# Two sweeps of a bidirectional mLSTM and attention layer run on without the barrier between them, with the second sweep's iteration reordered

### What does this kernel compute?

```python
x = x                                   # (2, 8192, 1024), c: (2, 1024)
hmix = rms_norm(x, g_norm1) * (1 + scale1) + shift1          # adaLN from c @ w_mod
q_a, k_a, v_a, q_m, k_m, v_m, o_m, gates = split(hmix @ w_in)
att = rms_norm(banded_attention(q_a, k_a, v_a, sink), g_attn_out)   # |t-s| <= 128, 8 heads, ALiBi
q_m, k_m = split(silu(centred_dwconv(concat(q_m, k_m))))
h_fwd = mlstm_chunkwise(q_m, k_m, v_m, i_f, f_f)             # 4 heads of 128, chunks of 128
h_bwd = flip(mlstm_chunkwise(flip(q_m), flip(k_m), flip(v_m), flip(i_b), flip(f_b)))
h_m = sigmoid(o_m) * rms_norm(h_fwd + h_bwd, g_mlstm_out)
x = x + gate1 * (concat(att, h_m) @ w_out)
hff = rms_norm(x, g_norm2) * (1 + scale2) + shift2
g, up = split(hff @ w_ffn_in)                                # d_ff 2816
return rms_norm(x + gate2 * ((silu(g) * up) @ w_ffn_out), g_final)
```

### What does the change do?

- There is one list of keys for both sweeps. Engines add to the barrier count and go on; only the DMA queue of SyncE (before it reads back what was stored), the fifth FFN weight load and the first writes into mixT wait for it.
- The last group of four chunks is not stored and loaded again: the second sweep reads q, k, v and weighted k, and the last three forward states, where they lie. The forward state after chunk 15 is not computed.
- w_out is loaded and scaled among the last attention blocks ("wo"); the row of gate1 comes from one product and two matmuls ("dg", "g1") there. The row of gate2 moves into the first group of the FFN. The FFN's w_in lies in eight tiles and is requested at k = 0, 1, 3, 4, 6, 7, 9, 10 behind GpSimd's product, instead of at every even k ahead of it.
- Both readouts are handled at one place on VectorE: five small operations for both denominators, where it was eight; the forward half is written to hf and the backward half is multiplied and added in four operations. GpSimd's addition of the halves is gone; it takes over the decay of the backward state. The output gate is multiplied in before the norm's scale, which ScalarE now applies in four operations ("hs").
- op(k) comes one iteration later, and first in its iteration; E comes ahead of bq, S behind the readouts. The squares go to hm2.
- Buffers are laid out anew.

The diff, cut to its core:

```diff
-NO_PSUM = ("gate", "sq", "rs")
+NO_PSUM = ("cf", "dg", "wo", "endA", "hs", "sq", "rs")
...
+            if S == 15:
+                light += [[], [("dg",)], [("g1",)], [("wo", 0), ("wo", 1)]][i]
...
-    tail = [("kt", 15, 0), ("kt", 15, 1)] + [("kvf", n) for n in range(12, 16)]
+    tail = [[("kt", 15, 0), ("wo", 2)], [("kt", 15, 1), ("wo", 3)]] + [[("kvf", n), ("wo", n - 8)] for n in range(12, 15)]
+    tail += [[("cf", 15), ("wo", 7)]]
+    back = order_b()
     while tail or att:
-        L += att[:2] + tail[:1]
+        L += att[:2] + (tail[0] if tail else [])
         att, tail = att[2:], tail[1:]
-    return L
+    return L + [("endA",)] + back
 
 
 def order_b():
+
     L = []
-    for n in range(NT - 1, -3, -1):
+    for n in range(NT - 1, -4, -1):
+        if n + 3 < NT:
+            L.append(("op", n + 3))
+        if 0 <= n + 2 < NT:
+            L.append(("hs", n + 2))
         if n >= 0:
-            L += [("bq", n), ("E", n), ("S", n)]
-        if n + 2 < NT:
-            L.append(("gate", n + 2))
+            L += [("E", n), ("bq", n)]
         if 0 <= n + 1 < NT:
             L += [("Rf", n + 1), ("Rb", n + 1)]
         if n >= 0:
+            L.append(("S", n))
+        if 0 <= n + 2 < NT:
+            L.append(("hT", n + 2))
+        if n >= 0:
             L.append(("kvb", n))
-        if n + 2 < NT:
-            L.append(("hT", n + 2))
         if 0 <= n + 1 < NT:
             L += [("sq", n + 1), ("rs", n + 1)]
-        if n + 2 < NT:
-            L.append(("op", n + 2))
     return L
...
+            def g1(key):
+                b = open_(ev, key)
+                pe.wait_ge(s_dg, 1)
+                for half in range(2):
+                    ins = pe.matmul(b[:, half, :], lhsT=ones_f, rhs=dg8[:, 4 * half:4 * half + 4, :].rearrange("p a b -> p (a b)"),
+                                    start=True, stop=True)
+                ins.then_inc(s_mm["g1"], 1)
+
+            def endA(key):
+                for kind in A_KINDS:
+                    pe.wait_ge(s_mm[kind], ev.total[kind])
+                pe.sem_inc(s_endA, 1)
 
...
-                b = open_(evb, key)
+                b = open_(ev, key)
                 vg = vgb_ring[(k // 4) % 2]
                 C = cfl_ring[k % 3] if d == 0 else cbb_ring[k % 2]
                 pe.wait_ge(s_rd["S"], k + 1)
                 pe.wait_ge(s_qt, k + 1)
-                if d == 0:
-                    pe.wait_ge(s_cfl[k % 3], 16 * (k // 3 + 1))
+                if d == 0 and k >= 3:
+                    pe.wait_ge(s_cfl[k % 3], 16 * (k // 3))
+                elif d == 0:
+                    pe.wait_ge(s_cast, 16)
                 else:
                     pe.wait_ge(s_cast, 16 + k + 1)
...
             def op(key):
                 k = k_of(key[1])
-                b = open_(evb, key)
+                b = open_(ev, key)
                 pe.wait_ge(s_wout, 8)
                 pe.wait_ge(s_at[k % 3], 16 * (k // 3 + 1))
                 for half in range(2):
                     for kc in range(8):
                         if half == 0 and kc == 4:
                             pe.wait_ge(s_rd["hT"], k + 1)
-                        ins = pe.matmul(b[:, half, :], lhsT=mixT_ring[k % 3][:, kc, :], rhs=Wout[:, kc, half * 512:half * 512 + 512],
+                        ins = pe.matmul(b[:, half, :], lhsT=mixT_ring[k % 3][:, kc, :], rhs=Wout[kc][:, half * 512:half * 512 + 512],
                                         start=(kc == 0), stop=(kc == 7))
                 ins.then_inc(s_mm["op"], 1)
 
-            step = {"bq": bq, "E": E, "S": S_, "Rf": R, "Rb": R, "kvb": kvb, "hT": hT, "op": op}
-            for key in evb.order:
+            step = {"hx": hx, "xt": xt, "v": v, "k": conv, "q": conv, "kt": kt, "kv": kv, "gt": gt, "gc": gc, "kvh": kvh,
+                    "kava": kava, "qa": qa, "o": o, "go": go, "sp": sp_, "sc": sc, "po": po, "aT": aT, "kvf": kvf,
+                    "g1": g1, "endA": endA, "bq": bq, "E": E, "S": S_, "Rf": R, "Rb": R, "kvb": kvb, "hT": hT, "op": op}
+            for key in ev.order:
                 if key[0] in step:
...
+                    if gi == 0 and f == 8:
+                        pe.wait_ge(s_dg, 2)
+                        for h in range(2):
+                            ins = pe.matmul(pairs[2][:, h, :], lhsT=ones_f, rhs=dg2[:, 4 * h:4 * h + 4, :].rearrange("p a b -> p (a b)"),
+                                            start=True, stop=True)
+                        ins.then_inc(s_gm, 1)
...
-                if n >= 2:
-                    act.wait_ge(d_cf[n % 2], 16 * (n // 2))
-                act.copy(out=cfb_ring[n % 2], in_=Cf_ring[n % 2]).then_inc(s_cast, 1)
+                if n >= 3:
+                    act.wait_ge(d_cf[(15 - n) % 3], 16 * (n // 3))
+                act.copy(out=cfl_ring[(15 - n) % 3], in_=Cf_ring[n % 2]).then_inc(s_cast, 1)
...
+            def hs(key):
+
+                k = k_of(key[1])
+                act.wait_ge(s_hn, k + 1)
+                act.wait_ge(s_ars, 32 + 2 * k + 2)
+                if k >= 2:
+                    act.wait_ge(s_mm["hT"], k - 1)
+                for h in range(4):
+                    ins = act.activation(out=hm2_ring[k % 2][:, h * 128:(h + 1) * 128], in_=hg_t[:, h, :], func=AF.Identity,
+                                         scale=hst_ring[k % 2][:, 8 + h:9 + h])
+                ins.then_inc(s_hg, 1)
+
...
             def sq(key):
                 k = k_of(key[1])
-                act.wait_ge(s_hs, k + 1)
-                if k:
-                    act.wait_ge(s_asq, 16 + k)
+                act.wait_ge(s_rd["Rb"], k + 1)
+                if k >= 2:
+                    act.wait_ge(s_mm["hT"], k - 1)
                 for h in range(4):
-                    ins = act.activation(out=jk_t[:, h, :], in_=hf_t[:, h, :], func=AF.Square, accum_out=hst_ring[k % 2][:, h:h + 1])
+                    ins = act.activation(out=hm2_ring[k % 2][:, h * 128:(h + 1) * 128], in_=hf_t[:, h, :], func=AF.Square, accum_out=hst_ring[k % 2][:, h:h + 1])
                 ins.then_inc(s_asq, 1)
...
-            for c in range(8):
-                if c >= 2:
-                    dve.wait_ge(s_gm, c - 1)
-                dve.tensor_scalar(out=dg_ring[c % 2], in0=ident_f, scalar1=modc[:, 16 + c:17 + c], scalar2=None, op0=ALU.mult).then_inc(s_dg, 1)
-            dve.wait_ge(s_gm, 8)
-            dve.tensor_copy(out=g1row.rearrange("p (a b) -> p a b", a=2), in_=pairs[0]).then_inc(s_gr, 1)
-            dve.wait_ge(s_gr, 1)
-
-            def wout_job(kc):
+            def dg(key):
+                dve.wait_ge(s_mm["kt"], 30)
+                dve.wait_ge(d_k[0], 32)
+                dve.tensor_tensor(out=dg8, in0=bc(ident_f.unsqueeze(1), [128, 8, 128]), in1=bc(modc[:, 16:24].unsqueeze(2), [128, 8, 128]),
+                                  op=ALU.mult).then_inc(s_dg, 1)
+
+            def g1(key):
+                dve.wait_ge(s_mm["g1"], 1)
+                dve.wait_ge(s_mm["xt"], 64)
+                dve.tensor_copy(out=g1row.rearrange("p (a b) -> p a b", a=2), in_=pairs[ev.slot[key]]).then_inc(s_rd["g1"], 1)
+
+            def wo(key):
+                kc = key[1]
                 dve.wait_ge(s_xb[kc % 3], 16 * (kc // 3 + 1))
-                dve.scalar_tensor_tensor(out=Wout[:, kc, :], in0=xb_ring[kc % 3], scalar=rs_c[:, kc:kc + 1], in1=g1row, op0=ALU.mult,
+                if kc == 0:
+                    dve.wait_ge(s_rd["g1"], 1)
+                    dve.wait_ge(s_xs, NG)
+                if kc == 4:
+                    dve.wait_ge(s_mm["q"], 12)
+                dve.scalar_tensor_tensor(out=Wout[kc], in0=xb_ring[kc % 3], scalar=rs_c[:, kc:kc + 1], in1=g1row, op0=ALU.mult,
                                          op1=ALU.mult).then_inc(s_wout, 1)
 
+            def endA(key):
+                dve.wait_ge(s_rd["kvf"], 15)
+                dve.wait_ge(s_rd["po"], NT)
+                dve.sem_inc(s_endA, 1)
+
             def S_(key):
-                n = key[1]
-                k = k_of(n)
-                b = singles[evb.slot[key]].rearrange("p (h t) -> p h t", h=4)
+                k = k_of(key[1])
+                b = singles[ev.slot[key]].rearrange("p (h t) -> p h t", h=4)
                 dve.wait_ge(s_rd["E"], k + 1)
                 dve.wait_ge(s_mm["S"], k + 1)
                 if k >= 2:
                     dve.wait_ge(s_mm["Rb"], k - 1)
+                if k == 0:
+                    dve.wait_ge(s_mm["kvf"], 12)
+                    dve.wait_ge(d_v[1], 16)
+                    dve.wait_ge(d_v[2], 16)
                 dve.tensor_tensor(out=PT_ring[k % 2].rearrange("p (g h) t -> p g h t", g=2), in0=bc(b.unsqueeze(1), [128, 2, 4, 128]),
                                   in1=Em_ring[k % 2].rearrange("p (g h) t -> p g h t", g=2), op=ALU.mult).then_inc(s_rd["S"], 1)
-                if k < 2:
-                    for kc in range(4 * k, 4 * k + 4):
-                        wout_job(kc)
-
-            def gate(key):
-                k = k_of(key[1])
```

(248 more changed lines are left out.)

221 lines of the change are left out of this document (91 added, 130 removed).

### What did one profiled run look like?

One profiled execution on the slowest core, in us unless ns is written; L12 is line 12 of the kernel. 1 busy time (PEld: TensorE's weight loads), 2 busy tenths in 40 slices (PEclk: granted clock), 3 DMA queues, 4 the chain that ended last, 5 costly groups with the idle time before them and its releaser, 6 DMA issues.

```text
span 1487.2 us, 26761 instructions; the slowest of 8 cores (1458.8 to 1487.2 us)
## 1 busy us (share of the span) xinstructions
PE 1131.8 (76%) x9308; PEld 830.5 (56%) x9308; DVE 678.1 (46%) x1281; ACT 553.5 (37%) x1081; POOL 544.0 (37%) x469
## 2 busy tenths in 40 slices
PE   0468798989877777743267566638999999999996
PEld 0357676876544545432244333327687687686783
DVE  3357678875645654552355454512232232233221
ACT  1467666765544554542133232202122122121221
POOL 2427667663454352452143233321123122121211
PEclk9979999999988888865577677868999999999999
DMA  9856965413201111124847766563011011010000
GB/s 287 247 164 193 233 198 170 158 62 113 84 19 68 47 65 47 61 84 109 258 119 182 198 162 183 153 143 99 15 44 58 1 58 57 1 58 32 27 30 29
DMA packets 46690, 160.40 MB, mean 108 GB/s; under 512 B 5216, under 2 KB 13792, under 8 KB 43488
## 3 DMA queue, kind: packets, MB, share of 16 engines
q1 hardware_dynamic: 43392, 130.76, 26.2%
q0 software_dynamic: 2592, 23.74, 9.3%
q10 hardware_dynamic: 576, 4.19, 0.9%
HBM read 148.83 MB, written 33.59 MB: 123 GB/s over the span
## 4 chain that ended last, share of the span: by engine, by line
PE 56%; DMA 12%; issue 10%; DVE 9%; ACT 7%; POOL 5%; SPq 1%; DVEq 0%; ACTq 0%; POOLq 0%
PE psum L845 21%; PE psum L861 10%; PE psum L560 6%; PE psum L802 5%; DMA xb<-w_out 3%; PE psum L540 2%; DMA x<-xp 2%; PE psum L543 2%; DMA vgb<-vg_s 2%; DMA gfin<-gfin_b 2%; DVE cv L1233 2%; POOL xs L1633 2%; PE psum L648 2%; DMA m_t<-m 2%; DMA x_s<-xb 1%
## 5 line engine op out<-in xcount | busy, mean ns | idle before, releaser
L845 PE MATMUL psum<-hfT,Wfi 128*128 128x256 bf16 x2816 | 313.1, 274 | 13.7 <-DVE hfT L1554 13.7
L845 PEld LDWEIGHTS psum<-hfT,Wfi 128*128 128x128 bf16 x2816 | 276.0, 98 | 48.0 <-issue 14.0
L1579 DVE TENSOR_TENSOR gu<-psum,sg 128x256 bf16<-128x256 f32 x176 | 73.9, 424 | 211.2 <-ACT sg L1147 209.3
L1633 POOL TENSOR_SCALAR xs<-x,st 128x1024 f16<-128x1024 f32 x55 | 158.9, 2890 | 9.8 <-POOL st L1627 9.8
L1658 POOL TENSOR_TENSOR PA<-Ex,EB 128x1024 bf16<-128x1024 f32 x48 | 114.0, 2383 | 129.5 <-ACT Ex L1009 129.4
L1147 ACT ACTIVATE sg<-psum 128x256 f32<-128x256 f32 x176 | 66.6, 383 | 239.4 <-PE psum L845 238.9
L861 PE MATMUL psum<-Wfo,gu 128*128 128x512 bf16 x704 | 153.3, 379 | 0.0
L560 PE MATMUL psum<-hT,Wk 128*128 128x258 bf16 x1024 | 130.5, 283 | 12.4 <-DVE cv L1236 7.1
L1753 POOL TENSOR_TENSOR x1r<-tt,x1r 128x1024 f32<-128x1024 f32 x16 | 38.5, 2404 | 246.0 <-DVE tt L1596 246.0
L560 PEld LDWEIGHTS psum<-hT,Wk 128*128 128x128 bf16 x1024 | 100.7, 101 | 30.1 <-issue 14.9
L861 PEld LDWEIGHTS psum<-Wfo,gu 128*128 128x128 bf16 x704 | 68.9, 98 | 81.4
(11 more groups left out here) (226 smaller groups left out, 1947.5 us busy)
## 6 DMA issues: line engine op xcount, KB each, us to landing
x<-xp SPq DMA_DIRECT2D x67, 512.0 KB, 5.2
wm<-w_mod SPq DMA_DIRECT2D x32, 512.0 KB, 4.7
Wfi<-w_fi POOLq DMA_DIRECT2D x8, 1408.0 KB, 13.7
xb<-xp SPq DMA_DIRECT2D x16, 512.0 KB, 4.7
x_s<-xb SPq DMA_DIRECT2D x16, 512.0 KB, 4.3
x1r<-x_s SPq DMA_DIRECT2D x16, 512.0 KB, 4.2
out<-oo SPq DMA_DIRECT2D x16, 512.0 KB, 2.9
Wfo<-w_fo POOLq DMA_DIRECT2D x2, 2816.0 KB, 33.4
```

The source lines that it names most:

```text
L845: ins = pe.matmul(banks[m % 4][:, half * 256:(half + 1) * 256], lhsT=Wfi[:, kc, c0:c0 + 128], rhs=hfT_ring[gi % 2][:, kc, :], start=(kc == ...
L1579: dve.tensor_tensor(out=gu[:, f, :], in0=banks[m % 4][:, 256:512], in1=sg_ring[m % 3], op=ALU.mult).then_inc(s_gu, 1)
L1633: pool.tensor_scalar(out=xs_ring[g % 8], in0=x_ring[x_slot[g]], scalar1=st[:, 2:3], scalar2=None, op0=ALU.mult).then_inc(s_xs, 1)
```

### How long did it take before?

| | before |
|---|---|
| time, median of 3 runs | 1488.48 us (1482.54 to 1493.19) |
| profiled execution, its own time | 1488.7 us |
| its span, slowest core | 1487.2 us (cores 1458.8 to 1487.2) |
| busy: PE, DVE, ACT, POOL | 1131.8, 678.1, 553.5, 544.0 us |
| chain that ended last | PE 56%, DMA 12%, issue 10%, DVE 9%, ACT 7%, POOL 5% |
| 0 to 690 us | first sweep |
| 690 to 978 us | second sweep, with what comes ahead of its first chunk |
| 978 to 1487 us | FFN |

### What did the forecast say?

The prediction took latency and a hand-over, not an engine, as the bound. First projection 43 us earlier and 15 periods of 10.8 us end the sweep 94 us earlier; less 5 us, 89 us saved: 1399 us, range 1374 to 1430.

### Faster or slower?

Change in run time: -3.5%.

| | before | after |
|---|---|---|
| time, median | 1488.5 us | 1435.8 us |
| ratio, with 95% interval | | 0.965 [0.9585, 0.9715] |
| profiled execution, its own time | 1488.7 us | 1432.6 us |
| span, slowest core | 1487.2 us (core 5) | 1431.1 us (core 6) |
| first projection, last projection (slowest core) | 756.1, 968.7 us | 719.6, 910.9 us |

The account below looks back on a forecast made before the run.

Parts of the forecast that it names:

- forecast of 89 us: Whole kernel: second sweep ends 94 us earlier, 5 us given back, 89 us saved; faster by over 1%: 0.96.
- The hand-over: Between the sweeps: without the 66 us from barrier to first output projection, that projection starts near 713, 43 us earlier.
- the 5 us it gave back: Deducted for w_out's work on VectorE among attention blocks, two more iterations of lag, and the gate row inside the FFN.
- The steady gap: Second sweep, per chunk: projection and decay matmuls 7.2 us, readout about 1, denominators and hf 1.9: about 10.2 us.
- The faster projections: Second sweep: below 10.2 us per chunk if TensorE's granted clock, 0.70 from 800 to 850, rises as gaps shrink.
- The allowance for the transfers: Second sweep: DMA engines 79% busy at the old pace, so 10.8 us per period; 15 periods end near 875.
- The FFN: Behind the second sweep: the barrier and the wait for the FFN's first loads stay; the gate row moves inside.
- The strongest way to a slower end: FFN weight requests squeeze group and x loads, w_out's scaling holds up attention; iterations stall past 13.5 us; near 1505 us; slower: 0.02.

### Why the forecast of 89 us was wrong

The kernel gained 53 us. By means over the eight cores, the hand-over between the sweeps gave 33 us and the second sweep 25 us, and 4.6 us were lost behind it. The main cause of the gain is thus work taken from behind the hand-over and off the loop of a chunk. The main cause of the shortfall is w_in, the 11.5 MB of FFN weights loaded during the sweep: on DMA engines that were already busy they made iterations wait, and took back nearly half of what the faster loop had saved. With these loads taken out of the sweep it took 143.2 us instead of 178.9.

1. **The hand-over, forecast 43 us, measured 33 us.** The first x addition of the second sweep moved from 759.6 to 726.9 us (mean of the cores). Right in kind, too large by 10 us, of which the forecast had allowed some in the 5 us it gave back. With the barrier alone put back, the first addition came 3.0 us later and the time stayed at 1434.8 us; two runs with one and the same hand-over differed by 3.9 us in that mean, so the barrier's 3 us are not clear of the spread. The saving is not the barrier's: before, the loads of w_out and of two groups were asked for behind it, and the chain held one wait of 24 us for w_out; now w_out is loaded and scaled under the last attention blocks and the last group stays on chip. Part of what is missing was paid there: GpSimd's products of the attention took 2.64 us each instead of 2.40 between 640 us and the end of the first sweep, and the eight scalings of w_out 1.63 us instead of 1.28; that they hold each other up is likely, but no run parts them. Attention ended at 693 us instead of 688 on the slowest cores.

2. **The steady gap, forecast 10.2 us, measured 10.3 us.** The number was right by luck, the reason wrong. The forecast said that each chunk ran as one loop because the projection stood last in its iteration. With the projection put back to its old place and lag, the median gap was 10.39 us against 10.29. With the scores put back ahead of the readouts it was 10.74. With gate, scale, bq and the decay of the backward state put back as well, it was 13.71, the 13.72 of before. The chain of waits on the slowest core says where the time went. Before, from the projection at 769.58 on, the exponential ends at 777.94, and then come

```profile
781.86 0.70 DVE hf L1513
...
782.91 5.61 PE psum L802 x16
```

and in the changed kernel

```profile
875.67 5.23 PE psum L853 x16
882.39 1.12 ACT Em L1151
...
884.69 0.17 DVE dn L1575
...
885.74 0.70 DVE hf L1587
```

From the end of the exponential to hf it was 3.9 us, with the norm's scale and the gate of 0.7 us each and their wait in it, and is 2.2 us. From the end of the projection to the end of the exponential it was 3.1 us and is 2.6, as bq stands behind E. So a loop with a projection of 5.2 to 5.3 us takes 11.1 us instead of 13.3. The rest is TensorE's clock: its granted clock goes from 0.77 (750 to 800) to 0.85 (720 to 760), a projection takes 3.6 us in about half of the iterations instead of 5.3, and these gaps are 9.5 us. The forecast's sum of 10.2 us had the old projection in it, to which the 11.1 belong, and let denominators begin 1 us after the exponential's start, where they begin 2.3 us after it (882.39 to 884.69): it left out the 1.1 us of the exponential itself. The faster projections, which it had only named as possible, hid that. The five small operations in place of eight, and the sum that GpSimd no longer makes, were in the kernel with 13.71 and gave nothing there.

3. **The allowance for the transfers, the step that failed.** The forecast went from 10.2 to 10.8 us per period to allow for DMA engines that were 79% busy, 9 us over the sweep. On the slowest core the fifteen periods took 191.3 us, 12.8 us each: 29 us more than the 162 us forecast, and most of the 37 us by which the time was missed. Mean over the cores: thirteen gaps shorter by 3.4 us should have given 44 us, and the sweep became 25 us shorter (204.2 to 178.9). Beyond the median pace, waits took 31 us, where they had taken 8. They went into a state of 129 KB, which on the slowest core landed 26 to 27 us after its request instead of 4.0 (median of these loads). With the loads of w_in taken out of the sweep, the sweep took 143.2 us with no gap above 11.2 us, the 2 MB groups still in it: **w_in's 11.5 MB on the same DMA engines cost the sweep 36 us**, in waits and in the clock that TensorE lost by them. Asking for the group behind the small loads gave back only 7 us, and asking for w_in at other iterations 12 us, with stalls where w_in had moved. So it is a backlog, not one unlucky order.

The trace of before held the warning twice. Its fifteen periods took 212.7 us, 14.2 us each and not the 13.5 of a steady one, with two waits for a group's load in the chain (first two lines). And its DMA engines were not evenly busy: the 79% stand in the stage with the first of these waits, while the stages around it had 64%, 62% and 62% (last three lines: busy PE, PEld, DVE, ACT, POOL; clock, DMA share, GB/s).

```profile
825.05 15.25 DMA vgb<-vg_s
...
890.30 13.30 DMA vgb<-vg_s
```

```profile
750.00:800.00 50.00, 32.98 (x253) 18.78 (x254) 29.11 (x63) 15.56 (x42) 19.62 (x16) 0.77 0.64 159
850.00:900.00 50.00, 33.64 (x268) 19.51 (x266) 23.37 (x49) 17.06 (x43) 17.22 (x16) 0.77 0.62 171
900.00:950.00 50.00, 31.69 (x256) 19.42 (x256) 26.15 (x59) 14.40 (x37) 17.55 (x14) 0.74 0.62 169
```

The allowance could have been sized from that trace. This is the queues' part of its window from 690 to 978 us (packets, MB, share of 16 engines over the window), and then that of the changed kernel from 690 to 920:

```profile
q1 hardware_dynamic: 14976, 37.79, 40.3%
q0 software_dynamic: 1440, 12.12, 24.5%
```

```profile
q1 hardware_dynamic: 12816, 30.31, 42.5%
q0 software_dynamic: 1152, 11.53, 31.1%
```

Before, 64.8% of 288 us is 187 us of full DMA work. Less w_out and one group (some 6 of 50 MB), that leaves about 165 us (an estimate) for a stretch that the forecast ended at 875, 185 us after 690: 89% busy throughout, which leaves a small load little chance of a free queue. Measured: 73.6% of 230 us, 169 us of work. Only work can be counted so; what is late is the small load at the end of the line. "DMA: Bandwidth & Descriptors" of the Trainium skill says, under "Queues, rings and completion order", that descriptors are consumed in ring order on each DMA engine, and that an engine takes turns between the queue rows it has work for, packet by packet. The trace agrees with both: the state asked for at 764.0 landed at 791.4, after the last tile of the group asked for at 761.6 to 762.9, which took 18.8 us, and both took their time while w_in, asked for from GpSimd's queue at 764.4 and 774.4, was under way.

4. **The FFN, forecast unchanged but for the row of gate2.** Right on the slowest cores: the first FFN matmul stood 39.1 us after the start of the last projection before (968.7 to 1007.9) and 39.5 us after (910.9 to 950.5). On average over the cores, the stretch from the last x addition to that matmul went from 30.8 to 33.6 us, for a reason that stays open, and the FFN itself from 479.2 to 481.0, with the row of gate2 now inside it.

The strongest way to a slower end, stalls past the old pace, did happen in single gaps (33.2 us) but not on average. With w_in behind the sweep the time was 1442.6 us, only 7 us above the changed kernel's, although the FFN had to wait for it: what those loads cost inside the sweep, they cost outside it, and a little more.

### What carries over to other kernels?

When a stage is made shorter, divide the DMA time that it holds (share times window) by its new length, not by the old one; near 0.9, expect small loads with one iteration of lead to land tens of microseconds late, as the 26 to 27 us here. A longer lead for them, or a smaller share for the bulk load, would be the next things to try; neither was tested. Read the DMA share over the whole stage, and look whether single iterations already wait for loads at the old pace. A loop is shortened by moving work off the path between two engines' hand-offs: here two operations of 0.7 us put elsewhere and one matmul group put behind another took 2.2 us off a loop of 13.3, and the clock that came with it another 1.6 us in half of the iterations, while a new place of the longest matmul group gave nothing. A barrier is cheap (some 3 us here, not clear of the spread); what is asked for behind it is not.

### What was not expected of the hardware?

A VectorE operation with both inputs in SBUF made no headway while GpSimd's product ran. With the gate and the norm's scale put back on VectorE between scores and readouts, the gate on 128x512 took 2.38 us on average, as its start fell on GpSimd's product of 2.13 us. With bq ahead of E and the decay on VectorE it did not fall there, and took 0.68 us. The scale took 1.40 and 0.69 us. Together that is 2.4 us of the 2.5 by which the median gap of the first, 16.2 us, exceeds the 13.7 of the second. Products of VectorE that read one input from PSUM kept their time under GpSimd's products: 1.23 us on 128x1024 with 1.1 us of overlap, as without. "SBUF — State Buffer" of the Trainium skill, under "SBUF: two separate sides", calls the port pair that the two engines share an exclusive lock, held for the whole instruction by whichever starts first of a GpSimd operation and a VectorE operation with two SBUF inputs, the latter only against a GpSimd operation that reads SBUF. The trace agrees: a gate that began 0.1 us after GpSimd's product of 2.13 us ended 0.54 us after it, later than its own 0.68 us would have let it.
